# Hybrid decoder trunk: when the retention part waits for a bank, prepares its state and sums its squares

## The diff under test

Three things. TensorE waits for `s_yev` only ahead of the transposes into bank 3, no longer ahead of all four banks. On VectorE the clearing of `state` and the product `qdT` come after the mask of the second pair, no longer ahead of the first. And the sums of squares of the first two tiles come after the mask of the seventh pair, no longer after the eighth and the waits that follow it. In the program of VectorE:

```diff
                 dv.wait_ge(s_tqe, 14)
-                chain(dv.memset(state, 0.0))
-                dv.tensor_tensor(qdT, hd[:, 0, :, 256:512], qdec, ALU.mult).then_inc(s_qd, 1)
+                def ret_squares(c):
...
                 for r in range(8):
...
                     dv.tensor_tensor(probs[:, r % 2, 256:384], bank[r % 2][:, 256:384], dmask[:, h, 0:128],
                                      ALU.mult).then_inc(s_stm, 1)
+                    if r == 1:
+                        chain(dv.memset(state, 0.0))
+                        dv.tensor_tensor(qdT, hd[:, 0, :, 256:512], qdec, ALU.mult).then_inc(s_qd, 1)
...
+                    if r == 6:
+                        ret_squares(0)
                     if r == 5:
                         make_lo(dv, base, 20 + FREED_AT[23])
                 dv.wait_ge(s_rot, 1)
                 dv.wait_ge(s_gate, NT)
...
-                ret_squares(0)
                 ret_gate(0)
                 ret_squares(1)
                 y_lo(0)
```

In the program of TensorE:

```diff
-                pe.wait_ge(s_yev, 4)
 
                 pe.wait_ge(s_rot, 1)
                 for j in range(4):
+                    if j == 3:
+                        pe.wait_ge(s_yev, 4)
                     turn(lambda q: pq[0][:, q, 128 * j:128 * j + 128], j, s_tq)
```

More of the change, by code:

```diff
@@ L1154, in _ @@
                 dv.wait_ge(s_tqe, 14)
-                chain(dv.memset(state, 0.0))
-                dv.tensor_tensor(qdT, hd[:, 0, :, 256:512], qdec, ALU.mult).then_inc(s_qd, 1)
+                def ret_squares(c):
+                    for t in (2 * c, 2 * c + 1):
+                        dv.wait_ge(s_rsq, t + 1)
+                        dv.tensor_reduce(ssr[:, 4 * t:4 * t + 4], sqr[:, t % 2, :].rearrange("p (h c) -> p h c", h=H),
+                                         axis=AX.X, op=ALU.add).then_inc(s_ssr, 1)
                 for r in range(8):
@@ L1175, in _ @@
                 dv.wait_ge(s_gate, NT)
[L1176 to L1180, removed]
                 def ret_gate(c):
```

## What the kernel has to compute

```python
def retention(q, k, v):
    ...
    scores = jnp.einsum('bhncd,bhnmd->bhncm', qc, kc) * dmask[None, :, None].astype(dt)
    o_intra = jnp.einsum('bhncm,bhnmv->bhncv', scores, vc)
    upd = jnp.einsum('bhnmd,bhnmv->bhndv', kc * k_decay[None, :, None, :, None].astype(dt), vc)
    def step(state, u):
        return state * chunk_decay[None, :, None, None] + u, state
    _, r_prev = lax.scan(step, jnp.zeros((b, h, dk, dv), dt), jnp.moveaxis(upd, 2, 0))
    r_prev = jnp.moveaxis(r_prev, 0, 2)
    o_cross = jnp.einsum('bhncd,bhndv->bhncv', qc * q_decay[None, :, None, :, None].astype(dt), r_prev)
    return (o_intra + o_cross).reshape(b, h, s, dv)

for l in range(DEPTH):
    ...
    ro = retention(rq, rk, rv)
    ro = rms_norm(ro, ret_norm_g[l][:, None, :])
    y_ret = jax.nn.silu(r_g) * merge_heads(ro)
    ...
    x = x + jnp.concatenate([y_ret, y_moba, y_mem], axis=-1) @ w_out[l]
    x = x + hier_moe(rms_norm(x, norm2_g[l]), ...)
```

## Where the time went without the edit

| what | value |
|---|---|
| time, median of 3 runs | 1183.69 us (1182.32 to 1188.83) |
| the profiled execution's own time | 1185.31 us |
| its span in the profile | 1183.4 us |
| TensorE (PE) busy | 1096.7 us, 93% |
| VectorE (DVE) busy | 897.9 us, 76% |
| ScalarE (ACT) busy | 714.6 us, 60% |

### Profiler output for the unedited kernel

The page is one execution under the profiler, slowest core; times in us unless marked ns, Lnnn a source line. Parts: engine busy times, 40 slices in busy tenths (PEclk is TensorE's granted clock), DMA queues, the critical chain, the costliest instruction groups (busy, mean ns, idle before and its releaser), DMA issues.

```text
span 1183.4 us, 18042 instructions
## 1 busy us (share of the span) xinstructions
PE 1096.7 (93%) x5562; PEld 913.5 (77%) x5562; DVE 897.9 (76%) x1310; ACT 714.6 (60%) x999; POOL 164.5 (14%) x238
## 2 busy tenths in 40 slices
PE   4999999999999999999569999989999999999990
PEld 3887887788788888888458878878878888888870
DVE  5459676647989999999394586674689999999973
ACT  6334432324888888888352354432378888888860
POOL 2000312001010110110400005110011012011111
PEclk9999999998999999999789999999999999999995
DMA  9532111208999979999763221202299996999965
GB/s 344 183 90 70 55 54 63 89 36 289 374 380 381 361 265 384 379 382 348 292 206 97 71 89 55 79 20 107 99 368 377 379 374 251 372 374 385 386 239 223
DMA packets 121872, 277.26 MB, mean 234 GB/s; under 512 B 13265, under 2 KB 13473, under 8 KB 121680
## 3 DMA queue, kind: packets, MB, share of 16 engines
q1 hardware_dynamic: 106912, 240.30, 55.9%
q0 software_dynamic: 14896, 36.19, 8.3%
HBM read 269.56 MB, written 23.07 MB: 247 GB/s over the span
## 4 chain that ended last, share of the span: by engine, by line
PE 78%; DVE 13%; DMA 4%; issue 3%; ACT 1%; POOL 0%; POOLq 0%; DVEq 0%; SPq 0%; ACTq 0%
PE bank L1451 22%; PE bank L1453 21%; PE bank L1452 21%; PE bank L1804 2%; PE bank L1483 2%; DVE w_lo L411 2%; PE bank L1603 1%; PE bank L1823 1%; PE bank L1597 1%; DMA hd<-pair_rows 1%; PE bank L1707 1%; PE bank L1661 1%; DVE x L970 1%; DMA xg<-h_scratch,slot_tok 1%; PE bank L1754 1%
## 5 line engine op out<-in xcount | busy, mean ns | idle before, releaser
L407 DVE TENSOR_TENSOR w_lo<-stage,w_hi 128x1024 fp32r<-128x1024 f32 x244 | 293.6, 1219 | 11.8 <-ACT w_hi L402 3.7
L402 ACT ACTIVATE w_hi<-stage 128x1024 fp32r<-128x1024 f32 x236 | 246.4, 1059 | 44.3 <-PE bank L1453 38.7
L1451 PE MATMUL bank<-w_hi,hT_hi 128*128 128x512 f32 x384 | 156.9, 409 | 4.6 <-DVE hT_lo L984 4.5
L1453 PE MATMUL bank<-w_hi,hT_lo 128*128 128x512 f32 x384 | 151.1, 393 | 0.0
L1452 PE MATMUL bank<-w_lo,hT_hi 128*128 128x512 f32 x384 | 150.7, 392 | 0.0
L407 DVE TENSOR_TENSOR more_lo<-stage,more_hi 128x1024 fp32r<-128x1024 f32 x124 | 146.1, 1217 | 3.1 <-ACT more_hi L402 2.1
L402 ACT ACTIVATE more_hi<-stage 128x1024 fp32r<-128x1024 f32 x124 | 127.9, 1061 | 15.5 <-PE bank L1453 12.3
L411 DVE TENSOR_TENSOR w_lo<-stage,w_hi 128x1024 fp32r<-128x1024 f32 x56 | 67.6, 1219 | 56.2 <-ACT w_hi L370 54.9
L370 ACT ACTIVATE w_hi<-stage 128x1024 fp32r<-128x1024 f32 x56 | 58.7, 1055 | 82.6 <-PE bank L1453 82.6
L1451 PE MATMUL bank<-w_hi,xgT_hi 128*128 128x512 f32 x264 | 103.9, 393 | 1.1 <-DVE xgT_lo L1351 1.1
L1453 PE MATMUL bank<-w_hi,xgT_lo 128*128 128x512 f32 x264 | 103.8, 393 | 0.0
(11 more groups left out here) (263 smaller groups left out, 2031.0 us busy)
## 6 DMA issues: line engine op xcount, KB each, us to landing
stage<-in_w_exp_up SPq DMA_DIRECT2D x124, 512.0 KB
stage<-in_w_exp_gate SPq DMA_DIRECT2D x122, 512.0 KB
stage<-in_w_exp_down SPq DMA_DIRECT2D x122, 512.0 KB
stage<-in_w_in SPq DMA_DIRECT2D x40, 512.0 KB
stage<-in_w_out SPq DMA_DIRECT2D x16, 512.0 KB
stage<-in_w_mem_kv SPq DMA_DIRECT2D x8, 512.0 KB
h_scratch<-act POOLq DMA_DIRECT2D x8, 512.0 KB, 3.2
act<-pair_rows POOLq DMA_DIRECT2D x8, 512.0 KB, 6.4
```

Source lines behind the costliest of these rows:

```text
L402: eng.activation(x_hi[n % NX], src, ACT.Copy).then_inc(s_hi, 1)
L407: eng.tensor_tensor(x_lo[n % NX], src, x_hi[n % NX].bitcast(f32), ALU.subtract).then_inc(s_lo, 1)
L1451: pe.matmul(dst, l_hi, r_hi, start=start, stop=False)
L1453: return pe.matmul(dst, l_lo, r_hi, start=False, stop=stop)
```

## Forecast, written ahead of the run

One dependent chain handed between engines, no transfer, was taken to set retention. Gains of 0.75 + 0.35 + 1.5 = 2.6 us a layer, 5.2 us in two, less a few tenths, gave 5.0 us: 1178.7 us, range 1175.5 to 1182.5.

## Timing with the edit

About level: a run takes 0.42% less time than it did.

| | before | changed |
|---|---|---|
| time, median of 22 runs each | 1186.08 us (1181.18 to 1190.28) | 1181.24 us (1177.24 to 1184.24) |
| ratio, with its 95% interval | | 0.9958 [0.9948, 0.9969] |
| the profiled execution's own time | 1185.31 us | 1178.39 us |
| its span | 1183.4 us | 1176.5 us |

The changed kernel is faster by 0.42%, 5.0 us of 1186.

What follows compares the result with a forecast made beforehand.

Steps and rivals of the forecast that it cites:

- The wait for bank 3: At retention's start, first transposes run while VectorE still reads attention's output; gains VectorE's idle 0.75 us a layer.
- The state and the product: Before retention's first mask, clearing and product hold VectorE past the first scores; moving them behind the second gains about 0.35 us.
- The sums: Sums of squares, 1.27 us, fit 1.54 us idle before the last mask; output projection starts 1.5 us earlier a layer.
- ScalarE's way: Before the output projection: squares from 207.15 us (1.08), two copies (about 0.54 each), low parts (about 0.65); start about 210.3 us.
- The carry to the end: Behind retention TensorE is busy nearly throughout, so 5.2 us in two layers reaches the end less a few tenths: 5.0 us.
- The way to the other side: Behind retention TensorE's clock stays low for some 25 more matmuls a layer, 0.2 us each; near 1189 us; chance of slower 0.05.

## Afterwards

### Why the prediction was right

Forecast was 1178.7 us from 1183.69, a gain of 5.0 us or 0.42%; measured was a ratio of 0.9958 [0.9948, 0.9969], again 0.42%, 1181.24 us against 1186.08. (The time itself came out 2.5 us above the forecast, because the median of three runs that it started from lay 2.4 us below that of 22.) The main cause of the gain is that VectorE no longer makes the chain of retention wait: from the last attention tile's reciprocal to the first matmul of the output projection the first layer took 24.49 us before and 22.01 after, 2.48 us less, the second the same, 5.0 us in sum. The three terms of the sum, 2.6 us a layer, were each off by 0.08 to 0.14 us, and in part the errors cancel.

- **The wait for bank 3** (TensorE now waits for VectorE's read only at the bank that needs it) was put at 0.75 us, VectorE's idle time behind its read, and not at TensorE's 1.02. With this part alone the distance fell from 24.49 to 23.64 us in the first layer. The start of VectorE's copies moved by 0.83: besides the idle time, back-to-back operations of VectorE overlap by about 0.08.
- **The state and the product** (cleared and computed behind the second mask of the scores, no longer ahead of the first) were put at 0.35 us. That was the term furthest off in proportion. Before, the first mask began at 192.79 us, not at 192.87 where the product ends, and from the end of the scores, 192.47 us, to a mask takes 0.09: 192.79 - 192.47 - 0.09 is 0.23. With this part alone the distance fell by 0.21 us.
- **The sums** of squares of the first two tiles (now in VectorE's idle time before the last mask) were put at 1.5 us and gave 1.42: with them alone the distance was 23.07 us. The prediction saw that the first norm and gate on VectorE would not pass on its whole advance (the moved sums brought it 1.64 us forward), but put the limit on ScalarE's squares and copies alone. The chain of the changed kernel shows ScalarE's first square, then VectorE's two sums of the last tiles, 1.28 us, then the low parts. With the low parts ahead of those sums the output projection began 0.21 us earlier, and then VectorE waited 1.11 us for ScalarE. The step that missed is that VectorE's last two sums stand ahead of its low parts in program order; the size hardly suffered, since the two limits lie 0.2 us apart. There is luck in the size too. The terms named for ScalarE's way, 1.08 + 1.08 + 0.65 from 207.15 us, add up to 209.96 us and a gain of 1.85, and not to the 210.3 us and 1.5 that the prediction wrote. With the low parts first, where ScalarE does set the start, that way took 3.03 us, 0.2 more than the terms; with the sums in the path it took 3.23.
- **The carry to the end** was argued from TensorE's being busy behind retention, "less a few tenths". In the changed kernel's 22 executions the granted clock averaged 0.968, as in 40 of the kernel before, and the time differs by the 5.0 us of the stage. In the other direction, sixteen extra clearings lengthened retention by 42 us in two layers and the profiled span by 46.9, and nothing was taken up behind it. So a stage's change goes through whole as far as these runs can tell; the tenths are not resolved.
- **The way to the other side**, TensorE's clock staying low behind retention, was priced at 10 us and given a small chance. No execution of the changed kernel came near 1189 us; the longest took 1184.24. But the clock did move. From the output projection to the experts' first hidden transposes the two layers took 88.9 and 85.7 us before, 85.6 and 90.3 after: one gained 3.3, the other lost 4.6. The agreement with the forecast to a tenth of a microsecond is better than this scatter earns. With the sums alone moved, retention gains 2.1 us less in two layers than in the changed kernel, yet the kernel took 1177.07 us, ratio 0.9930 [0.9911, 0.9949], with stretches of 85.8 and 85.7 us and a mean clock of 0.972. Why its clock fell less stays open; undoing the bank wait alone in the changed kernel gave 85.7 and 87.1 us and 0.9938 [0.9917, 0.9960], which doesn't settle it. And with the bank wait moved alone the clock could fall inside retention: five of 14 executions took 1197.59 to 1201.04 us at a mean clock of 0.953 to 0.955, and in the profiled one of them the second retention took 33.10 us in place of 24.49. So the danger is real and can cost more than the prediction put on it; that none of the 22 executions of the changed kernel met it is not explained by any step of the prediction.

The Trainium skill, page TensorE: Matmul & The Clock Gate, section Part 1: The HAM clock gate, states that the gate passes either all or half of the pulses by the recent activity, that this varies from run to run, and that for modeling the ramp costs under 1% of a typical kernel's span. The traces agree with the two levels (1.00 and 0.50 over whole windows) and with the variation: the mean clock of the changed kernel's executions lay between 0.964 and 0.974, and their times spread over 7.0 us, 0.6% of 1181. That recent activity decides is not borne out by itself, since behind the pause of 10.26 us the clock was 0.50 for 24 us with TensorE busy throughout. There the lower clock cost more than the page's figure for the ramp: 23 us of the 42 in the two retentions, 2% of the changed kernel's 1181 us.

### What to carry to other kernels

Where engines hand one chain back and forth, price a moved operation by the idle time at the place it leaves and by what stands next in program order on every engine up to the next hard start; the engine that waits need not be the one whose idle time is won (here TensorE waited 1.02 us, and 0.83 was won, VectorE's 0.75 and a small overlap). Expect a chain's gain to arrive nearly whole if TensorE is busy behind it, but measure it in the stage: in the time of the kernel the clock scatters by as much as a few such gains. Never read a change of some microseconds from one profiled pair; cut the spans at milestones first, and set the mean granted clocks of many executions beside each other. And take many executions of a kernel in which only a wait has moved: here the clock fell further in five of 14.

### What the runs showed of the hardware

TensorE's clock can stay at half for most of a stage in which the engine is busy. Behind a pause of 10.26 us it was 0.50 over 24 us, with TensorE busy for all of them in the matmuls of retention, and it was back at 1.00 about 3 us before the output projection. Windows of the second layer of the kernel with only the bank wait moved show the same (0.50 from 775 to 798 us, busy for all 23), and there no single wait of TensorE in retention ahead of the fall was longer than 0.99 us:

```profile
772.00:776.00 4.00, 2.94 (x17) 2.41 (x18) 2.25 (x7) 0.00 (x0) 0.00 (x0) 0.85 0.00 0
776.00:780.00 4.00, 4.00 (x15) 3.14 (x14) 1.69 (x5) 0.00 (x0) 0.00 (x0) 0.50 0.00 0
780.00:800.00 20.00, 20.00 (x82) 17.46 (x82) 8.28 (x24) 4.10 (x7) 0.00 (x0) 0.53 0.09 27
```

Within one kernel the mean granted clock orders the times: over the 22 runs of the changed kernel it lay between 0.964 and 0.974, and a straight line through them gives 0.7 us less for every 0.001 more (correlation -0.78); over the 40 executions of the kernel before it gives 1.0 (correlation -0.71).

A chain of clearings of 128x512 on VectorE, each waiting for the one before, advances by 0.66 us per operation of 0.48 us; an operation that did not wait for the clearing ahead of it began 0.52 us behind it.
